# A two-layer diffusion trunk: the v rows of the expert retrieval fetched by token and summed on four column tiles

### What is the reference?

```python
def peer(h, wq, keys, u, v):
    # for a block of 128 tokens xb
    q = (xb @ wq).reshape(n, PEER_HEADS, 2, PEER_DK // 2)
    s = jnp.einsum('nhpd,hpkd->nhpk', q, keys)
    ts, ti = lax.top_k(s, PEER_TOPK)
    ...
    fs, fpos = lax.top_k(cand, PEER_TOPK)
    eidx = jnp.take_along_axis(cidx, fpos, axis=-1).reshape(n, PEER_HEADS * PEER_TOPK)
    g = jax.nn.softmax(fs, axis=-1).reshape(n, PEER_HEADS * PEER_TOPK)
    act = jax.nn.gelu(jnp.einsum('nkd,nd->nk', u[eidx], xb), approximate=False) * g
    return jnp.einsum('nk,nkd->nd', act, v[eidx])
```

### What was edited?

Both `u` and `v` go through one ring of buffers, 6 in `p` and 8 in `s`. The fetches of both are put in one list `FETCH`, sorted by the step in which they are used, and a fetch waits for the use of the one that had its buffer before.

A `v` fetch now brings the 128 rows of one token, one to a partition, in place of one row for each of 128 tokens. For its offsets the expert numbers must lie with choices on partitions and tokens in columns, and so must the weights. So `select_unit` also writes the numbers as f32 (`row_f`), and when all 128 dot products of a tile are weighted (step `turn_at(t)`, 134 and 274), TensorE transposes numbers and weights, VectorE copies the first back as integers (`row_noT`), ScalarE the second (`row_wT`).

Four tokens, one from each group of 32, make a quad. For a quad ScalarE writes four weight columns into a zeroed strip (column 31 of 64), and TensorE runs eight matmuls of 32x512 (two halves of D, four column tiles): the stationary operand is a slice of 32 columns of the strip, placed so that the weights stand in the column of the token and zeros in the rest, and `tile_position=(0, 32 * g)` puts group g on its own 32 columns of the array. Quads start at step 143 (tile 0) and 283 (tile 1), one each 4 steps. A tile of `s` thus runs its dot products in steps 0 to 127 or 128 to 255, and its v rows in 143 to 267 or 283 to 407. The steps of a retrieval grow from 162 to 270 for `p` and from 298 to 410 for `s`, and `RIDE` has other numbers. The diagonals are gone. Scale and shift of the last norm go to `hT` and `gate` in place of two row buffers.

```diff
-ROWBUF = {"p": 3, "s": 4}
+ROWBUF = {"p": 6, "s": 8}
...
-RIDE = {"s": {"proj": (0, 62, 39), "ret": (62, 82, 2), "prep": (82, 94, 3), "scan": (94, 130, 24), "merge": (130, 170, 60)},
-        "p": {"proj": (0, 112, 39), "ret": (112, 134, 2), "prep": (134, 150, 3), "scan": (150, 190, 12),
-              "merge": (190, 304, 60)}}
+RIDE = {"s": {"proj": (0, 110, 39), "ret": (110, 130, 2), "prep": (130, 142, 3), "scan": (142, 192, 24), "merge": (192, 280, 60)},
+        "p": {"proj": (0, 150, 39), "ret": (150, 180, 2), "prep": (180, 200, 3), "scan": (200, 260, 12),
+              "merge": (260, 420, 60)}}
...
+            strip = [area(STRIP + 256 * b, 256, r="p (g x) -> p g x", g=4) for b in range(2)]
...
-            END = meet(NROW - 1) + 3
+            def turn_at(t):
+                return 134 + 140 * t
+            def quad_at(t, j):
+                return turn_at(t) + 6 + 4 * j + 3
+            def token(m):
+                return 32 * (m % 4) + m // 4
+            END = quad_at(nt - 1, 31) + 3
+            FETCH = sorted([(P * t + k, 0, t, k) for t in range(nt) for k in range(P)] +
+                           [(quad_at(t, m // 4), 1, t, m) for t in range(nt) for m in range(P)])
...
             def pool_rows(pool):
+                i = 0
                 for v in range(END):
+                    while i < len(FETCH) and (i < NB or FETCH[i - NB][0] <= v):
+                        _, which, t, k = FETCH[i]
+                        if which and v < turn_at(t) + 3:
+                            break
+                        if which:
+                            if k == 0:
+                                pool.wait_ge(sem("no_T"), at("no_T", t + 1))
+                            offset = row_noT[t][:, token(k):token(k) + 1]
...
+                        if i >= NB:
+                            row_used(pool, i - NB)
+                        pool.indirect_dma_start(rowbuf[i % NB], None, v_rows if which else u_rows,
...
             def act_rows(act):
-                        nc.scalar.activation(diag[made % 4], ident, ACT.Copy, scale=row_w[t][:, k:k + 1])\
-                            .then_inc(sem("diag"), 1)
...
+                            if v == quad_at(t, j) - 2:
+                                if 32 * t + j >= 2:
+                                    act.wait_ge(sem("v_used"), at("v_used", 32 * t + j - 1))
+                                columns = row_wT[t].rearrange("p (g i) -> p g i", g=4)[:, :, j:j + 1]
+                                nc.scalar.activation(strip[j % 2][:, :, 31:32], columns, ACT.Copy).then_inc(sem("strip"), 1)
...
             def pe_rows(pe):
-                        for c in range(2):
-                            ins = nc.tensor.matmul(row_acc[c][:, :], diag[n % 4], vrow[n % NB][:, 512 * c:512 * (c + 1)],
-                                                   start=(k == 0), stop=(k == P - 1))
-                        ins.then_inc(sem("v_used"), 1)
...
+                        if v == turn_at(t):
+                            pe.wait_ge(sem("row_w"), at("row_w", P // GROUP * (t + 1)))
+                            pe.wait_ge(sem("peer_res"), at("peer_res", 2 * t))
+                            nc.tensor.transpose(row_acc[0][:, 0:P], row_f[t], ident)
+                            nc.tensor.transpose(row_acc[1][:, 0:P], row_dot[t], ident).then_inc(sem("rows_T"), 1)
...
+                                for c in range(2):
+                                    for g in range(4):
+                                        if c == 0:
+                                            rows.append(row_here(pe, 1, t, 4 * j + g))
+                                        ins = nc.tensor.matmul(row_acc[c][32 * g:32 * g + 32, :],
+                                                               strip[j % 2][:, g, 31 - j:63 - j],
+                                                               rows[g][:, 512 * c:512 * (c + 1)],
+                                                               start=(j == 0), stop=(j == 31), tile_position=(0, 32 * g))
+                                ins.then_inc(sem("v_used"), 1)
```

More of the change, by code:

```diff
@@ L154, in per_mix @@
     rows = P * nt
-    n.update({"chosen": units, "final_tops": units, "final_exp": units, "u_used": rows, "v_used": rows, "diag": rows,
-              "row_gelu": rows // GROUP, "row_w": rows // GROUP, "peer_res": 2 * nt, "lnf_in": 32, "x_done": nt})
+    n.update({"chosen": units, "final_tops": units, "final_exp": units, "u_used": rows, "v_used": rows // 4, "strip": rows // 4,
+              "row_gelu": rows // GROUP, "row_w": rows // GROUP, "rows_T": nt, "no_T": nt, "w_T": nt,
+              "peer_res": 2 * nt, "lnf_in": 32, "x_done": nt})
     return n
 GROUP = 16
-LAG = 32
-GAP = 8
 UNITS = {"p": [(0, 0, 2), (0, 2, 2), (0, 4, 4)], "s": [(0, 0, 2), (0, 2, 2), (0, 4, 4), (1, 0, 4), (1, 4, 4)]}
@@ new lines, in turn_at @@
+            def turn_at(t):
[7 more added lines that the diff above has]
+                           [(quad_at(t, m // 4), 1, t, m) for t in range(nt) for m in range(P)])
+            FETCH_NO = {f[1:]: i for i, f in enumerate(FETCH)}
@@ new lines, in row_here, with row_used @@
+            def row_here(eng, which, t, k):
+                i = FETCH_NO[which, t, k]
+                per = [len(range(b, 2 * NROW, NB)) for b in range(NB)]
+                eng.wait_ge(sem(f"row_in_{tag}{i % NB}"), 16 * (per[i % NB] * l + i // NB + 1))
+                return rowbuf[i % NB]
+            def row_used(eng, i):
+                _, which, t, k = FETCH[i]
+                if which:
+                    eng.wait_ge(sem("v_used"), at("v_used", 32 * t + k // 4 + 1))
+                else:
+                    eng.wait_ge(sem("u_used"), at("u_used", P * t + k + 1))
@@ L2035, in act_rows @@
             def act_rows(act):
-                made = 0
                 for v in range(END):
@@ L2046, in act_rows @@
                         act.wait_ge(sem("u_used"), at("u_used", GROUP * (c + 1)))
[L2047 to L2056 removed]
+                        nc.scalar.activation(row_dot[t][:, cols], row_dot[t][:, cols], ACT.Gelu).then_inc(sem("row_gelu"), 1)
+                    for t in range(nt):
+                        if v == turn_at(t) + 2:
+                            act.wait_ge(sem("rows_T"), at("rows_T", t + 1))
+                            nc.scalar.activation(row_wT[t], row_acc[1][:, 0:P], ACT.Copy).then_inc(sem("w_T"), 1)
+                            act.wait_ge(sem("w_T"), at("w_T", t + 1))
+                            if t == 0:
+                                act.wait_ge(sem("strip_clear"), 2 * (nth_of(tag, l) + 1))
+                        for j in range(32):
+                            if v == quad_at(t, j) - 2:
[3 more added lines that the diff above has]
+                                nc.scalar.activation(strip[j % 2][:, :, 31:32], columns, ACT.Copy).then_inc(sem("strip"), 1)
                     if v == END - 1:
```

119 lines of the change are left out of this document (57 added, 62 removed).

### What did one profiled run look like?

The page is one execution under the profiler, slowest core; times in us unless marked ns, Lnnn a source line. Parts: engine busy times, 40 slices in busy tenths (PEclk is TensorE's granted clock), DMA queues, the critical chain, the costliest instruction groups (busy, mean ns, idle before and its releaser), DMA issues.

```text
span 4383.9 us, 53928 instructions
## 1 busy us (share of the span) xinstructions
PE 3300.6 (75%) x21455; PEld 2052.8 (47%) x21455; DVE 2124.1 (48%) x5284; ACT 789.9 (18%) x1990; POOL 1746.3 (40%) x1738
## 2 busy tenths in 40 slices
PE   5878589659998638776888775986699972776776
PEld 2767466327675324333555444653477740222222
DVE  3352754555403486645643246445552158755441
ACT  0231121222211101122121110212211110111111
POOL 1000334423210146665566332344231115777773
PEclk8989799979999769997999987998799996999998
DMA  8506667736454679997789865685454537999996
GB/s 308 195 14 226 180 225 251 256 129 202 152 189 138 235 250 345 344 340 255 262 315 392 296 189 177 225 299 209 142 196 146 191 120 259 380 394 380 402 408 215
DMA packets 346473, 1077.48 MB, mean 246 GB/s; under 512 B 30466, under 2 KB 34696, under 8 KB 346096
## 3 DMA queue, kind: packets, MB, share of 16 engines
q0 software_dynamic: 231168, 829.37, 53.8%
q1 hardware_dynamic: 115056, 244.66, 15.5%
HBM read 1070.24 MB, written 3.67 MB: 245 GB/s over the span
## 4 chain that ended last, share of the span: by engine, by line
PE 45%; DMA 18%; DVE 16%; POOL 12%; issue 6%; ACT 3%; SPq 0%; DVEq 0%; ACTq 0%
PE ps L2072 15%; DMA arena<-in_peer_v,arena 13%; POOL arena L1952 11%; PE ps L569 6%; PE ps L1552 5%; DVE arena L2017 3%; PE ps L1565 2%; DMA ring<-in_w_mod 2%; PE ps L1661 2%; DMA arena<-in_peer_u,arena 2%; PE ps L1280 2%; PE ps L1578 1%; PE ps L1288 1%; PE ps L1242 1%; PE ps L406 1%
## 5 line engine op out<-in xcount | busy, mean ns | idle before, releaser
L2072 PE MATMUL ps<-arena 128*128 128x512 f32 x3072 | 1559.7, 641 | 602.9 <-DMA arena<-in_peer_v,arena 492.2
L1952 POOL DMA_INDIRECT arena<-in_peer_u,arena x768 | 842.7, 1097 | 1223.7 <-DVE arena L2017 939.0
L2072 PEld LDWEIGHTS ps<-arena 128*128 128x128 f32 x3072 | 568.5, 200 | 1421.4 <-issue 977.5
L2017 DVE CUSTOM_DVE_ANT_1 arena<-arena,hT 128x1024 f32<-128x1024 f32 x768 | 929.5, 1222 | 606.4 <-DMA arena<-in_peer_u,arena 594.5
L1952 POOL DMA_INDIRECT arena<-in_peer_v,arena x768 | 784.8, 1022 | 721.0 <-PE ps L2072 544.2
L569 PE MATMUL ps<-hT,ring 128*128 128x256 f32 (+1 forms) x2496 | 464.3, 346 | 120.9 <-DVE arena L593 111.7
L569 PEld LDWEIGHTS ps<-hT,ring 128*128 128x128 f32 x2496 | 410.4, 205 | 203.0 <-DVE arena L593 115.9
L2054 ACT ACTIVATE arena<-const,arena 128x128 f32<-128x128 f32 x768 | 285.1, 396 | 894.5 <-PE ps L2072 880.8
L1552 PE MATMUL ps<-hT,ring 128*128 128x128 f32 (+1 forms) x1536 | 263.7, 329 | 1.9 <-DMA ring<-in_w_in 1.3
L1552 PEld LDWEIGHTS ps<-hT,ring 128*128 128x128 f32 x1536 | 237.6, 193 | 48.7 <-issue 28.6
L1599 DVE TENSOR_TENSOR arena<-ps,arena 128x128 f32<-128x128 f32 (+1 forms) x32 | 11.5, 358 | 300.5 <-PE ps L1565 300.5
(11 more groups left out here) (332 smaller groups left out, 3545.4 us busy)
## 6 DMA issues: line engine op xcount, KB each, us to landing
ring<-in_w_in SPq DMA_DIRECT2D x60, 2048.0 KB, 10.2
ring<-in_w_mod SPq DMA_DIRECT2D x24, 2048.0 KB, 9.1
ring<-in_w_br SPq DMA_DIRECT2D x12, 2048.0 KB, 8.9
ring<-in_w_out SPq DMA_DIRECT2D x8, 2048.0 KB, 9.1
ring<-in_peer_wq SPq DMA_DIRECT2D x8, 2048.0 KB, 7.9
arena<-in_peer_u,arena POOLq DMA_INDIRECT x768, 6.5
arena<-in_peer_v,arena POOLq DMA_INDIRECT x768, 6.3
ring<-in_w_in SPq DMA_DIRECT2D x4, 1536.0 KB, 8.9
```

The source lines that it names most:

```text
L1952: pool.indirect_dma_start(buf[n % NB], None, table, bass.IndirectOffsetOnAxis(ap=row_no[t][:, k:k + 1], axis=0))\
L2017: nc.vector.tensor_tensor_reduce(row, row, hT[:, :, P * (t0 + t):P * (t0 + t + 1)], 1.0, 0.0, ALU.mult, ALU.add, row_dot[t][:, k:k + 1]).t ...
L2072: ins = nc.tensor.matmul(row_acc[c][:, :], diag[n % 4], vrow[n % NB][:, 512 * c:512 * (c + 1)], start=(k == 0), stop=(k == P - 1))
```

### What were the times without the change?

| | us |
|---|---|
| time, median of 3 runs | 4403.35 |
| lowest and highest run | 4385.29, 4405.1 |
| time of the profiled execution | 4385.74 |
| its span | 4383.9 |
| mean granted TensorE clock in it | 0.898 of full speed |

### Did it help?

The kernel now needs 4.0% less time.

The changed kernel takes 4222.09 us (median of 4 runs, 4215.97 to 4232.37), the kernel before 4404.23 (4385.29 to 4410.5) on the same chip: a ratio of 0.9596, 95% interval 0.9561 to 0.9631. The forecast was 4160 in a range of 4050 to 4460: faster by 5.5%, where it is 4.1%. The profiled execution has a span of 4214.2 us, 170 less than before (4383.9).

What follows compares the result with a forecast made beforehand. The prediction took fetching to bound the tail, TensorE merge and scan of mix s, and v landings the chain elsewhere. 4384 - 286 - 82 + 137 = 4153, plus 2 is 4155, taken as 4160 us; range 4050 to 4460.

Steps and rivals of the forecast that it cites:

- The quad: TensorE's eight matmuls for four v rows: column tiles run together, 2.0 us per quad where four rows cost 7.8.
- The mixes of s: Mixes s0 and s1: 261 us leave the chain, 118 come back, 143 us less each, 286 for both.
- the strips: ScalarE's weight strips: it loses 768 diagonals and gets 192 strips, counted at nothing.
- the saving: Merge of each s mix: 57 us of v products leave TensorE, 20 quads x 2.0 = 40 come back.
- the landings: Merge of each s mix: a quad's last two rows come about 7.4 us after the last quad, hidden behind 8 us.
- Mix p1: Mix p1, 1045 us: proj -37, steps 150 to 260 +49, merge -94; sum -82 us.
- The other two: Mix p1: steps 150 to 260, 27 cycles of 12.7 us, 343 against 294, +49; merge 270 for 364, -94.
- The tail: Last 784 us become 921, +137: 283 before v, 28 cycles of 12.7 = 356, 36 quads of v alone 230.
- Serial tiles: Rival on TensorE: tiles work one after another, a quad takes 7.2 us, +391, 4777 us, slower; chance 15%.
- pairs in order: Rival on TensorE: pairs leave in program order, 3.9 us per quad, 4390 us, no change; chance 17%.
- that rival: VectorE takes the freed time: all dots added to proj end on the chain, 4330 us; chance 13%.
- The point at which the sign turns: Whole kernel: total about linear between quads of 2.0 and 7.2 us, change crossing zero at some 4.2 us.

Runs made afterwards that it cites:

- the last experiment: Kernel with buffers freed by row and the old scheme in the tail, ScalarE going two places further before merge's norm: 4053.18 us, ratio 0.9225.
- The fillers: Changed kernel with matmuls nobody reads added in the tail, five after each quad up to step 256, one after each later: 4227.93 us, ratio 0.9611.

### Why the forecast held, and where it did not

**The quad**, 2.0 us forecast, 1.92 measured, and 2.05 from start to start. This step carried the sign, and it was right in its mechanism: the trace of row tiles foretold column tiles. The Trainium skill, "TensorE: Matmul & The Clock Gate", in the part on packing small matmuls, has matmuls keep their program order at start and end. The rival took from it that a pair of records holds up the next tile, 3.9 us. The runs don't bear that out: 1.92 us on four tiles, and 3.63 on two. In the quad at 1090.85 four records start within 0.02 us, and the next four 0.43 us behind them, so the tiles work side by side record by record. The Trainium skill's figure for three tiles, in the same part, is 2.38; four give 3.67 here.

**The mixes of s**, -143 each forecast, -136 and -137 measured, but as a sum of parts that partly cancel. Proj gave 35 (forecast 30), scan 35 (41). Ret and prep gave 77 where 55 were forecast: with all v rows out of it little came back, and the "stage's own waits" were put too high. Merge lost 12 where 17 were to be gained, a miss of 29 us in each mix of s, and three terms of the prediction failed there.

First, the strips were put at nothing, having looked at how busy ScalarE is, not at what a strip is queued behind. That is 10.6 us, shown by the last experiment, and TensorE's records run slowly for a moment behind it: the quad took 3.64 us.

Second, the saving was taken from busy time, 57 us against 20 x 2.0. In the order of TensorE 30 rows went at 1.71 us and 19 quads came at 2.05, which is 12 us less and not 17.

Third, the landings were said to hide behind the 8 us of other work between two quads. By the trace of s0 they don't always: three quads got their last rows late, and one chunk of output weights (3.0 us) came late too. The chain of merge and one such quad:

```profile
by line: PE ps L1551 28.9%; PE ps L1564 15.8%; PE ps L2123 13.9%; PE ps L1577 8.7%; PE ps L1660 8.0%; DMA arena<-in_peer_v,arena 6.7%; DMA ring<-in_w_out 4.8%; ACT hT L532 2.1%; DVE stat L248 1.9%; PE ps L1674 1.2%; POOL arena L1998 1.1%; i
```
```profile
1263.28 1.98 PE L2123 MATMUL ps<-arena 128*32 128x512 f32 x6
1266.34 1.90 PE L2123 MATMUL ps<-arena 128*32 128x512 f32 x10 [1.08 <-DMA arena<-in_peer_v,arena]
1268.18 3.72 PE L1660 MATMUL ps<-hT,ring 128*128 128x256 f32 x16
```

It holds TensorE for 4.9 us in place of 1.85; the three together lose some 8. In the last experiment, without the strip's wait, merge takes 255 us, 1 less than before the change and some 15 above the forecast. That these two terms make up the rest is reckoned from one trace; no run isolated them.

**Mix p1**, -82 forecast, -17 measured: the part that was mis-sized most. Its first term held: proj took 341 us (350 forecast), with VectorE as the next bound. The other two were both too short. The prediction's rows end the scan at 2210, 18 us ahead of the first gate; cut at the same place, ret, prep and scan took 385 us where 343 were forecast, and the rest 301 where 270 were (the table above has 400 and 286). In the first of the two stretches 28 quads start from 1737.2 to 2110.2, one each 13.8 us, where 12.7 had been taken and 14 was the upper bound. In the tail the same cycle did take 12.7, so the length was right for a stretch with nothing but fetches and too short for this one. In merge 34 quads start 8.4 us apart, where the forecast had 6.3 and 1.4 for the weights. The chain by line in ret and prep of p1 says what is different, and so does the longest cycle:

```profile
by line: DMA arena<-in_peer_v,arena 31.5%; POOL arena L1998 19.2%; PE ps L2123 19.2%; issue 7.1%; DVE arena L2050 3.4%; DVE arena L1407 1.3%; ACT arena L1328 1.1%; PE ps L1190 1.0%; ACT arena L1330 1.0%; PE ps L1197 0.9%; DVE arena L1420 0.
```
```profile
1909.77 6.76 PE L2123 MATMUL ps<-arena 128*32 128x512 f32 x16 [10.73 <-DMA arena<-in_peer_v,arena]
...
1931.26 3.64 PE L2123 MATMUL ps<-arena 128*32 128x512 f32 x16 [12.74 <-DVE arena L1440]
```

Landing, issuing and quads with their dots are 80% of that chain, and all of the chain in the tail's loop. The other 20% are the mix's own steps on the way (VectorE's L1407, ScalarE's L1328, TensorE's L1190 and others), since v products ride inside their order; once TensorE waited 12.74 us for VectorE's L1440 before it came to the next quad. The prediction built its cycle from fetches and a quad alone. That the mix's own steps are what made it longer is read from the chain; no run isolated it. Release by row takes 18 us from the first stretch, 0.7 per cycle, and 19 from merge.

**The tail**, +137 forecast, +120 measured, the whole tail 904 us for 921. The terms: 288 us to the first quad (283 forecast), 12.7 per cycle (12.7), 6.05 per quad of v alone (6.4). The cycle is built as the prediction said. In the mean of the tail's cycles 4.4 us pass from the end of a quad to the start of the fourth v fetch (4.0 forecast), 6.2 till it lands (4.9 to 6.5), and 2.1 from there to the end of the next quad (1.7 to 3.4). But 12.7 itself was in part luck: the middle of its bounds is 12.3, no term is given for the rest, and the time behind the landing, put at the middle between full and half clock, is nearly that of full clock. The fillers shorten it by 0.2 us, and that is all that the clock was worth. Release in fours is a true cost, 76 us in the tail. With release by row the tail is still 828 us, for 784 before. The likely rest is the stretch in which v cannot start: 144 fetches are made in it where 179 were made before, and 35 at 1.28 us make 45 us, an estimate that no run isolated.

**The rivals.** Serial tiles (4777 us, a quad of 7.2) and pairs in order (4390, a quad of 3.9) were made by experiment with quads of 7.05 and 3.63 us and gave 4797 and 4400. Their condition does not hold, and their totals came this near in part by luck: counted from the kernel as it ran, the two cost 575 and 178 us, where the prediction had 617 and 230 above its forecast, and that forecast was 62 us too low. VectorE did become the bound in proj of p1, but not at the price of that rival: 310 of 341 us, with the landings that had stood there gone. The point at which the sign turns was put at 4.2 us per quad, where the prediction's own figures make 4.1 (244 us at 119 per us). It is 3.6, chiefly because the kernel starts 62 us higher, most of it the missing gain of p1.

### What carries over to other kernels?

Products of a row vector with a large matrix need few of the array's columns. On four column tiles four of them took 1.92 us here, where one tile took 7.05. A us won on a step counts in the stages that TensorE bounds, and where the step stands between a landing and the next fetch, as in the tail, which on one tile took 126 us more. When several rows are consumed by one step, finish one row before the next and release its buffer as it is done: one shared semaphore cost 121 us here, where the whole change brought 182. And ask of a small helper step, such as a strip of 0.3 us, not how busy its engine is but what stands ahead of it in that engine's order.

### What was not expected of the hardware?

- f32 matmuls on four column tiles, each being two records, run side by side: 1.92 us for 16 records of 512 columns, 3.63 on two tiles, 7.05 on one.
- Going from full-width to 32-column tiles and back shows no idle time in the timeline and still costs TensorE some 0.33 us per quad, 2.05 from start to start for 4 x 0.43.
- In a loop bound by landings, raising the granted clock from 0.75 to 0.98 shortened the cycle from 12.7 to 12.5 us and changed the kernel's time by nothing that could be measured (4222 and 4228 us).
- The way in which buffers come free changes what DMA delivers from the same fetches: 328 GB/s released in fours, 391 row by row, at the same 512 KB per fetch.
